# Expert gathers regrouped by head, lists built between dots, and the combine split into four column groups

## The chip, the cores and the metric

The kernel runs on one core of a Trainium2 chip, as one launch, with all data in fp32. The metric is the device time in microseconds (us), the median of three runs. The profile is one execution of the same program, taken by the hardware profiler. TensorE is called PE, VectorE DVE, ScalarE ACT, GpSimd POOL and SyncE SP, as in the profile.

## The reference, cut to what matters

One layer of a decoder runs over 256 prompt tokens and 32 sample tokens. After two mixers and an output projection come the PEER experts, where most of the time goes:

```python
def peer(h, w_q, sub_keys, u, v):
...
        q = (hb @ w_q).reshape(PEER_BLOCK, PEER_HEADS, 2, PEER_HALF)
        s = jnp.einsum('thcd,hcnd->thcn', q, sub_keys).astype(jnp.float32)
        sv, si = lax.top_k(s, PEER_TOPK)
        cand = (sv[:, :, 0, :, None] + sv[:, :, 1, None, :]).reshape(PEER_BLOCK, PEER_HEADS, kk)
...
        fv, fpos = lax.top_k(cand, PEER_TOPK)
        eidx = jnp.take_along_axis(cidx, fpos, axis=-1)
        wts = jax.nn.softmax(fv, axis=-1)
        act = jax.nn.gelu(jnp.einsum('thkd,td->thk', u[eidx], hb).astype(jnp.float32), approximate=False)
        return jnp.einsum('thk,thkd->td', (wts * act).astype(hb.dtype), v[eidx])
```

Each of the 288 tokens picks 16 experts in each of 8 heads, so 128 rows of `u` and 128 rows of `v`, 1024 floats each. `u` and `v` lie side by side in one table, so that one expert is one row of 8 KB, one token needs 1.0486 MB, and all of them 302 MB. The row of the token is multiplied with each `u` row and summed (the dot), passed through gelu, weighted, and the `v` rows are added up by these factors (the combine).

## The kernel before

The tokens are three tiles: A and B, 128 prompt tokens each, and C, the 32 sample tokens (with 16 meta tokens in the mixers). The PEER part takes them in the order C, A, B. All queues are written out by hand; engines meet by semaphores.

Ahead of the experts, PE projects the merged mixer rows by `w_out` for C, A and B in this order (L748), then turns the normalized rows, computes the queries of C (L777: 32 rows by 512 columns), its scores (L789), and the queries and scores of A (L512, L799). DVE finds the best 16 keys of each half, the best 16 sums and the expert numbers of a head ("routing") in steps; the routing of C is done at once, that of A and B in steps between the dots of the tile before.

The experts run token by token, with eight slots `uv` of 128 rows, one row per partition:

- POOL (`token`) copies the token's 128 expert numbers into `islot`, makes a one-hot matrix, waits until the token eight places ahead has been combined, and issues the gather (L453).
- PE (`spread_row`) copies the token's row to all 128 partitions with four one-pass matmuls of 512 columns (L836, L837: a high and a low part, two halves), into one of two pairs of PSUM banks.
- DVE (`dot`) multiplies that with the 128 `u` rows and sums (L1558).
- ACT (`weigh_experts`) makes the gelu and a 128x128 matrix `wz` that has the 128 factors in the token's column and zeros elsewhere.
- PE (`combine`) multiplies `wz` with the 128 `v` rows and adds the result into the tile's two banks: two fp32 matmuls of 128x512, which the chip runs as four passes (L844). On PE a token's combine stands behind the spreading of the token two places later.

For C the row copy contracts over 32 rows, for A and B over 128.

Of the kernel before, what the change touches and what calls it, by code (L numbers as in the profile page):

```python
# [15 lines left out]
P = 128  # L16
D = 1024
# [15 lines left out]
FLOOR = -3.0e38  # L33

# [15 lines left out]
           reset=NT, hsel=AH, batch=DEC_B * SAMP, batch_rows=DEC_B, iota=TOPK, spot=255)  # L50
# [4 lines left out]
CST_COLS = _n  # L55


def shape_constants():
# [34 lines left out]
    c["spot"][:, 127] = 1.0  # L93
    return np.concatenate([c[k] for k in CST], 1)


def psum_jobs():
# [25 lines left out]
    jobs += [(f"wo{n}.{t}", "v") for t in ORDER for n in range(2)]  # L123
    jobs += [(f"h2T{C}.{half}", "v") for half in range(2)] + [("kk0", "v"), ("kk1", "v")]
    jobs += [("pqs0", "a"), ("pqs1", "a"), ("pqsT", "a"), ("pss", "a")]
    jobs += [(f"h2T{t}.{half}", "a") for t in (A, B) for half in range(2)]
    for i in range(5):
        jobs += [(f"pq{h}", "a") for h in range(2 * i, 2 * i + 2) if i < 4]
        jobs += [(f"ps{A}.{i - 1}", "a")] * (i > 0)
# [13 lines left out]
UNITS += [("wo0", "wo0.1"), ("wo1", "wo1.1"), ("wq0", "pq3"), ("wq1", "pq7")]  # L143
# [3 lines left out]
PLACE = (0, 1, 6, 7, 2, 3, 4, 5)  # L147
LIST_AHEAD = (1, 2, 0)
SUM_BANK = (4, 6, 4)
LATE_BANK = 7  # L150
LIST_BANK = (None, 6, 4)
GROUP0 = {C: 0, A: OUTS[C] // NS, B: (OUTS[C] + OUTS[A]) // NS}


def hybrid_step(nc, x_prompt, x_sample, cache_k, cache_v, state_gla, meta_tokens, g_mix, w_in, w_gate_up, b_gate,
                sinks, g_gla, w_a, w_b, w_out, g_ffn, w_pq, sub_keys, peer_uv, g_final, cst_in,
                y_prompt, y_sample, nk_prompt, nv_prompt, ns_prompt, nk_sample, nv_sample, ns_sample):
    with ExitStack() as ctx:
        def sb(name, shape, dt=F32):
            return ctx.enter_context(nc.sbuf_tensor(name, shape, dt))  # L160

        def overlay(room, *variants):

            found, most = {}, 0
            for variant in variants:
                with ExitStack() as turn:
                    for name, shape, *dt in variant:
                        found[name] = turn.enter_context(nc.sbuf_tensor(name, shape, *(dt or [F32])))
                most = max(most, sum(int(np.prod(v[1][1:])) for v in variant))
            sb(room, [P, most])  # L170
            return found

        def sem(name):
# [5 lines left out]
        cst = sb("cst", [P, CST_COLS])  # L179
        x = sb("x", [P, 3, D])  # L180
        hT = sb("hT", [P, KT, NT])
        gvec = sb("gvec", [19, P])
        gT = sb("gT", [P, 19])
        gffn = sb("gffn", [P, D])
        stat = sb("stat", [P, 4, 4])

        o1 = overlay("room_ring", [("ring", [P, RING, 4096]), ("mT", [P, KT, NT]), ("yaT", [P, AG, NT]),
                                   ("ybT", [P, BH, NT])], [("uv", [P, NS, 2 * D])])
        ring, mT, yaT, ybT, uv = (o1[k] for k in ("ring", "mT", "yaT", "ybT", "uv"))

        mixer = [("qkv", [P, 3, 768]), ("qT", [P, AG, NT]), ("kz", [P, AKV, NT]), ("kTs", [P, SAMP]),
                 ("kcT", [P, DEC_B, P]), ("vc", [P, DEC_B, P]), ("sinkb", [P, AH]), ("sinkr", [P, 1]),
                 ("sinkt", [P, AH]), ("soft", [P, 6, AH]), ("softs", [P, 6, 2]), ("qs", [P, 2, P]),
                 ("qzs", [P, DEC_B, P]), ("pss", [P, 2, 160]), ("pz", [P, 2, 4 * P]), ("pnT", [SAMP, 2, P]),
                 ("ya", [P, 512]), ("vb", [P, 3, 512]), ("gate", [P, BH, NO]),
                 ("wgu", [RANK, 256]), ("lrT", [RANK, NT]), ("eb", [P, 2, NT]), ("bcum", [P, 2, NT]),
                 ("kt", [P, 2, NT]), ("ket", [P, 2, NT]), ("qh", [P, BH, NT]), ("atm", [P, 2, BH, P]),
                 ("ats", [SAMP, BH, SAMP]), ("ke", [P, 3, 2, P]), ("s0", [P, 2, DEC_B, BV]), ("oss", [P, 3, 4, BH])]
        m = {}
        with ExitStack() as mixers:  # L200
            for name, shape in mixer:
                m[name] = mixers.enter_context(nc.sbuf_tensor(name, shape, F32))

            with ExitStack() as turn:
                m["kc"] = turn.enter_context(nc.sbuf_tensor("kc", [P, DEC_B, P], F32))
            m["st"] = mixers.enter_context(nc.sbuf_tensor("st", [P, 5, 2, BV], F32))

            for variant in ([("hrow", [P, 3, D])],
                            [("ropet", [P, 10, 2 * ROPE]), ("so", [P, 2, P]), ("sm", [P, AH, 256]),
                             ("pT", [P, AH, 2, P])],  # L210
                            [("qsz", [P, BH, DEC_B, SAMP]), ("vblk", [SAMP, DEC_B, BV]), ("yb", [P, 3, 512]),
                             ("sga", [P, 2, NT])]):
                with ExitStack() as turn:
                    for name, shape in variant:
                        m[name] = turn.enter_context(nc.sbuf_tensor(name, shape, F32))
        (qkv, qT, kz, kTs, kcT, vc, sinkb, sinkr, sinkt, soft, softs, qs, qzs, pss, pz, pnT, ya, vb, gate, wgu,
         lrT, eb, bcum, kt, ket, qh, atm, ats, ke, s0, oss) = (m[k] for k, _ in mixer)
        kc, st, hrow, ropet, so, sm, pT, qsz, vblk, yb, sga = (m[k] for k in (
            "kc", "st", "hrow", "ropet", "so", "sm", "pT", "qsz", "vblk", "yb", "sga"))

        vbT = sm[:, 0:5, :].rearrange("p h k -> p (h k)")[:, 0:BH * NT].rearrange("p (h n) -> p h n", h=BH)
        h2hi = sb("h2hi", [P, 3, D], F32R)
        h2lo = sb("h2lo", [P, 3, D], F32R)
        h2 = sb("h2", [P, 2, D])
        h2c = sb("h2c", [P, D])
        keys = sb("keys", [P, PH, P])
        kbd = sb("kbd", [P, PH, 2 * PK])
        qp = sb("qp", [P, PH, NO])
        sc = sb("sc", [P, 3, PH, 2 * PK])
        gfin = sb("gfin", [P, D])  # L230

        pqrow = sc[0:SAMP, B, 0:4, :].rearrange("r h n -> r (h n)")
        less = sb("less", [P, 2, 2, PK])
        sv = sb("sv", [P, 2, 2, TOPK])
        si = sb("si", [P, 2, 2, TOPK], U32)
        sif = sb("sif", [P, 2, TOPK])
        cand = sb("cand", [P, 2, TOPK * TOPK])
        cand2 = sb("cand2", [P, 2, TOPK * TOPK])
        fv = sb("fv", [P, PH, TOPK])
        fpos = sb("fpos", [P, 2, TOPK], U32)  # L240
        fij = sb("fij", [P, 2, TOPK], U32)
        fijf = sb("fijf", [P, 2, TOPK])
        pick = sb("pick", [P, 2, TOPK, TOPK])
        eij = sb("eij", [P, 2, TOPK])
        turned_s = sb("turned_s", [P, SAMP])
        route = sb("route", [P, 2, PH, TOPK])
        wsum = sb("wsum", [P, 2, PH])
        onehot = [sb(f"onehot{s}", [P, P], F32R) for s in range(NS)]
        wz = [sb(f"wz{s}", [P, P]) for s in range(NS)]
        islot = [sb(f"islot{s}", [P, 1], I32) for s in range(NS)]  # L250
        dots, acts = sb("dots", [P, NS]), sb("acts", [P, NS])
        idxT = sb("idxT", [P, NO], I32)
        wT = sb("wT", [P, NO])

        h2hold = [h2[:, 0, :], h2[:, 1, :], h2c[:, :]]

        def C_(name):
# [12 lines left out]
        router_landed = sem("router_landed")  # L270
# [23 lines left out]
        x2_ready = sem("x2_ready")  # L294
        h2_high, h2_split = sem("h2_high"), sem("h2_split")
        kbd_ready = sem("kbd_ready")
        fv_ready, w_exp, routed = sem("fv_ready"), sem("w_exp"), sem("routed")
        late_scored, late_kept = sem("late_scored"), sem("late_kept")
        lists_turned, listed, weights_listed = sem("lists_turned"), sem("listed"), sem("weights_listed")
        idx_copied, onehot_ready = sem("idx_copied"), sem("onehot_ready")  # L300
        spread, dotted, factored, wz_ready, combined = (sem(k) for k in ("spread", "dotted", "factored", "wz_ready",
                                                                       "combined"))
        acc_read = sem("acc_read")
# [17 lines left out]


        w_in_v = w_in[0].rearrange("(k p) n -> p k n", p=P)

        def slot(unit, k):
            s = UNIT_AT[unit] % RING
            return ring[:, s, :].rearrange("p (k n) -> p k n", k=k)
# [24 lines left out]
        def unit_ready(eng, unit):  # L352
            eng.wait_ge(unit_landed[UNIT_AT[unit] % RING], landed_at[unit])

        def held(eng, value):

            return value if isinstance(value, int) else eng.snap(value)
# [4 lines left out]
        def _(sp):  # L362
            for dst, src in ((gvec[0:8, :], g_mix[0].rearrange("(k p) -> k p", p=P)),
                             (gvec[8:16, :], g_ffn[0].rearrange("(k p) -> k p", p=P)),
                             (gvec[16:18, :], b_gate[0].rearrange("(k p) -> k p", p=P)), (gvec[18:19, :], g_gla)):
                sp.dma_start(dst, src).then_inc(gains_landed, 16)
            sp.dma_start(x[:, A, :], x_prompt[0, 0:128, :]).then_inc(x_in[A], 16)
            sp.dma_start(x[:, B, :], x_prompt[0, 128:256, :]).then_inc(x_in[B], 16)
            sp.dma_start(x[0:SAMP, C, :], x_sample.rearrange("b t d -> (b t) d")).then_inc(x_in[C], 16)
            sp.dma_start(x[SAMP:SAMP + META, C, :], meta_tokens).then_inc(x_in[C], 16)  # L370
            for n, (unit, _) in enumerate(UNITS):
                if unit == "wq1":
# [34 lines left out]
            for i in range(3):  # L407
                sp.wait_ge(y_out[i], 16)
# [1249 lines left out]
```

## Time and profile before

| | |
|---|---|
| median of three runs | 1160.28 us (1159.3 to 1160.76) |
| span of the profiled execution, first to last instruction | 1158.2 us |
| what lies around the span (median less span) | 2.1 us |
| PE busy | 1126.9 us, 97% of the span |
| DVE, ACT, POOL busy | 579.9, 374.4 and 429.0 us |
| first gather issued, first dot | 351.1 us, 368.9 us |
| last row of results made | 1155.0 us |

The times in the views count from the span's start. Two stretches are to be kept apart: up to about 350 us, with mixers, projections and the routing of C, and from there on the 288 tokens.

### The profile page before, as it was taken

What the parts mean: (1) busy time and instruction counts of PE and PEld (TensorE: products, weight loads), DVE (VectorE), ACT (ScalarE), POOL (GpSimd) and SP (SyncE); (2) the same over time, 40 slices, a digit from 0 to 9 for tenths busy, and PEclk for the clock granted to TensorE, in tenths of its full rate; (3) what the DMA queues carried; (4) which work ended last, traced back from release to release, by engine and by line L of the source; (5) the groups of instructions that cost most, each with busy time, mean ns of one, the idle gap of its engine ahead of it and who ended that gap; (6) DMA issues with size and microseconds to landing.
All of it is one profiled execution on the core that took longest, in us unless ns stands there. A gap on an engine that the chain in (4) does not pass through costs nothing.

```text
span 1158.2 us, 15740 instructions
## 1 busy us (share of the span) xinstructions
PE 1126.9 (97%) x3828; PEld 676.3 (58%) x3828; DVE 579.9 (50%) x1420; ACT 374.4 (32%) x1073; POOL 429.0 (37%) x893
## 2 busy tenths in 40 slices
PE   6999999999999999999999999999999999999997
PEld 4677777674457444555555555555555555555553
DVE  2133242321357996666666666654544444444443
ACT  2142221100122334433333333354433333333333
POOL 4000000000214544555555555555555545555550
PEclk9999789999999999999999999999999999999999
DMA  9624020536207899999999999999999999999992
GB/s 315 218 81 144 0 74 2 145 104 191 72 1 291 320 333 325 380 403 395 395 375 413 398 366 420 400 393 389 404 407 399 396 364 400 419 388 402 396 392 116
DMA packets 69147, 342.42 MB, mean 296 GB/s; under 512 B 8611, under 2 KB 20486, under 8 KB 32230
## 3 DMA queue, kind: packets, MB, share of 16 engines
q0 software_dynamic: 42496, 306.67, 67.7%
q1 hardware_dynamic: 26614, 35.30, 9.6%
q8 instruction: 18, 0.29, 0.1%
q14 instruction: 19, 0.16, 0.0%
HBM read 339.43 MB, written 3.54 MB: 296 GB/s over the span
## 4 chain that ended last, share of the span: by engine, by line
PE 84%; ACT 1%; DVE 0%; issue 0%; ACTq 0%; DVEq 0%
PE ps L844 43%; PE ps L836 12%; PE ps L837 12%; PE ps L512 6%; PE ps L748 4%; PE ps L726 1%; PE ps L732 1%; PE ps L777 1%; PE ps L707 1%; PE ps L740 1%; PE ps L799 1%; PE ps L694 0%; PE ps L697 0%; ACT hT L895 0%; ACT sc L895 0%
## 5 line engine op out<-in xcount | busy, mean ns | idle before, releaser
L844 PE MATMUL ps<-uv,wz 128*128 128x512 f32 x1152 | 545.9, 596 | 0.0
L1558 DVE CUSTOM_DVE_ANT_0 uv<-ps,uv 128x1024 f32<-128x1024 f32 x288 | 352.0, 1223 | 314.3 <-PE ps L837 307.8
L453 POOL DMA_INDIRECT uv<-in_peer_uv,islot x288 | 279.9, 972 | 372.0 <-PE ps L844 357.5
L836 PE MATMUL ps<-h2hi,onehot 128*128 128x512 f32 (+1 forms) x576 | 332.7, 578 | 1.3 <-issue 0.7
L844 PEld LDWEIGHTS ps<-uv,wz 128*128 128x128 f32 x1152 | 216.6, 190 | 172.8 <-issue 148.8
L837 PE MATMUL ps<-h2lo,onehot 128*128 128x512 f32 (+1 forms) x576 | 228.7, 397 | 0.0
L1061 ACT ACTIVATE acts<-dots 128x1 f32<-128x1 f32 x288 | 58.4, 203 | 460.6 <-DVE dots L1558 460.5
L836 PEld LDWEIGHTS ps<-h2hi,onehot 128*128 128x128 f32 (+1 forms) x576 | 108.4, 188 | 96.6 <-issue 67.4
L512 PE MATMUL ps<-hT,ring 128*128 128x288 f32 (+3 forms) x656 | 163.8, 407 | 0.8 <-ACT hT L895 0.8
L837 PEld LDWEIGHTS ps<-h2lo,onehot 128*128 128x128 f32 (+1 forms) x576 | 108.5, 188 | 74.9 <-issue 61.0
L512 PEld LDWEIGHTS ps<-hT,ring 128*128 128x128 f32 (+1 forms) x656 | 122.8, 189 | 36.3 <-issue 3.3
L1063 ACT ACTIVATE wz<-wz,acts 128x128 f32<-128x128 f32 x288 | 115.8, 402 | 9.3
L1058 ACT ACTIVATE wz<-cst,wT 128x128 f32 (+1 forms) x288 | 114.9, 399 | 9.1 <-issue 7.5
L436 POOL MEMSET kbd<- 128x2048 f32 x1 | 1.8, 1804 | 243.6 <-DVE mT L1376 243.6
L445 POOL CAST onehot<-cst 128x128 fp32r (+1 forms) x288 | 87.1, 302 | 0.0
L444 POOL COPY islot<-idxT 128x1 int32 (+1 forms) x288 | 58.9, 204 | 31.1 <-DVE idxT L1547 25.7
L748 PE MATMUL ps<-ring,mT 128*128 128x512 f32 (+1 forms) x96 | 41.6, 594 | 1.1 <-DVE mT L1376 1.1
L748 PEld LDWEIGHTS ps<-ring,mT 128*128 128x128 f32 (+1 forms) x96 | 15.5, 163 | 26.8 <-issue 25.2
L1374 DVE TENSOR_TENSOR sga<-ps,sga 128x288 f32<-128x288 f32 x8 | 3.7, 458 | 41.5 <-PE ps L732 41.5
L1558 DVE DVE_READ_ACCUMULATOR2_ANT dots<- 128x1 f32 x288 | 23.8, 82 | 0.0
L1015 ACT ACTIVATE sga<-ps 128x288 f32<-128x288 f32 x8 | 3.3, 410 | 61.8 <-PE ps L512 61.8
L1404 DVE TENSOR_TENSOR x<-x,ps 128x512 f32<-128x512 f32 (+1 forms) x6 | 4.1, 685 | 30.8 <-PE ps L748 30.8
(269 smaller groups left out, 658.8 us busy)
## 6 DMA issues: line engine op xcount, KB each, us to landing
ring<-in_w_in SPq DMA_DIRECT2D x6, 2048.0 KB, 11.0
ring<-in_w_in SPq DMA_DIRECT2D x5, 1024.0 KB, 5.5
uv<-in_peer_uv,islot POOLq DMA_INDIRECT x288, 7.1
ring<-in_w_out SPq DMA_DIRECT2D x2, 2048.0 KB, 8.0
ring<-in_w_peer_q SPq DMA_DIRECT2D x2, 2048.0 KB, 7.8
ring<-in_w_branch_a SPq DMA_DIRECT2D x8, 256.0 KB, 6.6
ring<-in_w_branch_b SPq DMA_DIRECT2D x4, 512.0 KB, 7.5
x<-in_x_prompt SPq DMA_DIRECT2D x2, 512.0 KB, 4.6
```

The lines of the kernel that those rows point to most:

```text
L444: pool.tensor_copy(islot[s][:, :], idxT[:, bass.ds(col, 1)]).then_inc(idx_copied, 1)
L445: pool.tensor_copy(onehot[s][:, :], ident[:, bass.ds(row, 1)].broadcast_to([P, P])).then_inc(onehot_ready, 1)
L453: pool.indirect_dma_start(uv[:, PLACE[s], :], None, peer_uv, bass.IndirectOffsetOnAxis(ap=islot[s][:, 0:1], axis=0)).then_inc(uv_landed[s] ...
L512: ins = pe.matmul(bank[0:n, 0:width], w[:, k, c0:c0 + n], hT[:, k, 0:width], start=(k == 0), stop=(k == KT - 1))
L748: ins = pe.matmul(bank[0:r, :], mT[:, k, COL[t]:COL[t] + r], w[:, k, :], start=(k == 0), stop=(k == KT - 1))
L836: pe.matmul(out, onehot[s][0:r, :], h2hi[0:r, t, cols], start=True, stop=False)
L837: ins = pe.matmul(out, onehot[s][0:r, :], h2lo[0:r, t, cols], start=False, stop=True)
L844: ins = pe.matmul(ps[:, SUM_BANK[i] + n, :], wz[s][:, :], uv[:, PLACE[s], D + 512 * n:D + 512 * n + 512], start=first, stop=last, skip_gro ...
L1058: act.activation(wz[s][:, :], spot[:, bass.ds(place, P)], ACT.Copy, scale=wT[:, bass.ds(row + COL[t], 1)]).then_inc(factored, 1)
L1061: act.activation(acts[:, s:s + 1], dots[:, s:s + 1], ACT.Gelu).then_inc(factored, 1)
L1063: act.activation(wz[s][:, :], wz[s][:, :], ACT.Copy, scale=acts[:, s:s + 1]).then_inc(wz_ready, 1)
L1558: dve.tensor_tensor_reduce(u, row_on_all, u, 1.0, 0.0, ALU.mult, ALU.add, dots[:, s:s + 1]).then_inc(dotted, 1)
```

## The change

A gather now holds 16 picks of **one head** for **eight tokens** instead of all picks of one token. A unit is 32 such gathers: unit 0 is all 8 heads of C, units 1 to 4 are the head pairs of A, and 5 to 8 those of B. So there are still 288 gathers of 128 rows. The row copy takes its eight tokens with a constant matrix `e4` that contracts over 32 rows (one of four row strips); `wz` has 32 columns, and the combine is four matmuls of 256 columns whose outputs lie in the four strips of 32 partitions: strip c holds columns 256c to 256c+255 of 32 tokens. `islot`, the one-hot matrices and both POOL copies per gather are gone; the lists of a unit come from a small matmul (`spread_lists`). `w_out` and the queries of C are computed in the same four strips, ahead of A and B; A's and B's projections run while DVE routes C. Queries and scores of a head pair are PE work between tokens, and the routing of unit n runs in 14 steps behind the dots of gathers 16(n-1) to 16(n-1)+13. Loops are written out. The final normalization works on quarters of rows; its sums over a row come from one more small matmul (`fq`), and each tile's result leaves in four transfers instead of one.

```diff
-            def combine(i, tk, g, s, first, last):
-                pe.wait_ge(wz_ready, tk + 1)
-                pe.wait_ge(uv_landed[s], 16 * (g + 1))
-                for n in range(2):
-                    ins = pe.matmul(ps[:, SUM_BANK[i] + n, :], wz[s][:, :], uv[:, PLACE[s], D + 512 * n:D + 512 * n + 512],
-                                    start=first, stop=last, skip_group_check=True)
-                ins.then_inc(combined, 1)
+            def combine(q):
...
+                pe.wait_ge(wz_ready, q + 1)
+                pe.wait_ge(uv_landed[s], 16 * (q // NS + 1))
+                bank, c0 = SUM_BANK[t] + part // 2, part % 2 * 256
+                for c in range(4):
+                    ins = pe.matmul(ps[32 * c:32 * c + 32, bank, c0:c0 + 256], wz[s][:, :],
+                                    uv[s][:, D + 256 * c:D + 256 * c + 256],
+                                    start=opens, stop=True, skip_group_check=True)
+                ins.then_inc(combined, 1)
...
+            def spread_rows(q):
...
+                lanes = slice(32 * j, 32 * j + 32)
...
+                if q >= 2:
+                    pe.wait_ge(dotted, q - 1)
+                for n in range(2):
+                    cols = slice(512 * n, 512 * n + 512)
+                    out = ps[:, 2 * (q % 2) + n, :]
+                    pe.matmul(out, e4[lanes, g % 4, :], high[t][lanes, cols], start=True, stop=False)
+                    ins = pe.matmul(out, e4[lanes, g % 4, :], low[t][lanes, cols], start=False, stop=True)
+                ins.then_inc(spread, 1)
...
+            def quarters_of(unit, job, rows):
...
+                for k in range(KT):
+                    for c in range(4):
+                        c0 = (c % 2) * 256
+                        ins = pe.matmul(bank[32 * c:32 * c + 32, 0:256], rows[:, k, :], w[c // 2][:, k, c0:c0 + 256],
+                                        start=(k == 0), stop=(k == KT - 1))
...
+            for q in range(2):
+                spread_rows(q)
+            for q in range(NQ):
+                if q + 2 < NQ:
+                    spread_rows(q + 2)
+                combine(q)
...
+                if q in WORK_Q:
+                    work(WORK_Q[q])
...
+            def gather(q):
...
+                if q >= NS:
+                    pool.wait_ge(combined, q - NS + 1)
...
+            for q in range(5):
+                gather(q)
+            need(pool, f"wo1.{B}")
+            pool.wait_ge(rows_normed, 4)
+            split(1, A, h2[:, 0, :])
+            for q in range(5, NS):
+                gather(q)
...
+            for q in range(NQ):
+                dot(q)
+                n = q // 16 + 1
+                if n < N_UNITS and q % 16 < 14:
...
+                    route_step(n, q % 16)
```

The program's order shows the moves. First PE from the last mixer projection on. Before (L748 is `w_out`, L777 and L789 the queries and scores of C, L512 and L799 those of A, L836 the first row copy):

```order
L732 MATMUL ps<-ybT,ring 128x288 x4
L748 MATMUL ps<-ring,mT 32x512 x16
L748 MATMUL ps<-ring,mT 128x512 x32
L760 MATMUL ps<-cst,h2c 128x32 x8
L768 MATMUL ps<-cst,keys 128x128 x8
L777 MATMUL ps<-ring,hT 32x512 x16
L783 MATMUL ps<-cst,sc 128x32 x8
L789 MATMUL ps<-kbd,qp 32x256 x8
L760 MATMUL ps<-cst,h 128x128 x16
L512 MATMUL ps<-hT,ring 128x256 x32
L799 MATMUL ps<-kbd,qp 128x256 x2
```

With the change (L789 is now `quarters_of`, L820 the scores of C, L777 `w_out` of A and of B, L828 the lists of C, L850 and L858 the queries and scores of A's first two heads):

```order
L760 MATMUL ps<-ybT,ring 128x288 x4
L789 MATMUL ps<-ring,mT 32x256 x32
L798 MATMUL ps<-cst,keys 128x128 x8
...
L813 MATMUL ps<-cst,pqc 128x128 x2
L820 MATMUL ps<-kbd,qpc 32x256 x8
L777 MATMUL ps<-ring,mT 128x512 x16
L828 MATMUL ps<-cst,lists 128x16 x4
L777 MATMUL ps<-ring,mT 128x512 x16
L838 MATMUL ps<-cst,h_117 128x128 x8
L850 MATMUL ps<-hT,wq_116 128x128 x16
L858 MATMUL ps<-kbd,qp 128x256 x2
```

C's scores now come behind C's own projections alone; A's and B's `w_out` and two heads of A stand between them and the first row copy.

Second, one token on PE, before (the row copy of the token two places later, then the combine):

```order
L836 MATMUL ps<-h2hi,onehot 128x512
L837 MATMUL ps<-h2lo,onehot 128x512
L836 MATMUL ps<-h2hi,onehot 128x512
L837 MATMUL ps<-h2lo,onehot 128x512
L844 MATMUL ps<-uv,wz 128x512 x2
```

and with the change, in tile A, at a place where a unit's lists follow:

```order
L890 MATMUL ps<-h2hi,e_142 128x512
L891 MATMUL ps<-h2lo,e_142 128x512
L890 MATMUL ps<-h2hi,e_142 128x512
L891 MATMUL ps<-h2lo,e_142 128x512
L910 MATMUL ps<-uv_156,wz_153 32x256 x4
L828 MATMUL ps<-cst,lists 128x16 x4
```

The row copy has the same four matmuls, over 32 rows; the combine has four of 256 columns in place of two of 512, and units' work stands behind some of them.

Third, DVE between dots (L1648 is the dot and the reading of its sum). With the change, two of the steps that stand behind a dot:

```order
L1648 ISA uv_155,dots<-ps,uv_155 128x1024
L1648 ISA dots 128x1
L1526 MAX fv<-cand 128x8 x2
L1648 ISA uv_156,dots<-ps,uv_156 128x1024
L1648 ISA dots 128x1
L1528 MAX_INDEX fpos<-fv,cand 128x8 x2
```

Before, in tile C, a dot was followed by up to ten operations of a head:

```order
L1558 ISA uv,dots<-ps,uv 128x1024
L1558 ISA dots 128x1
L1438 MAX sv<-sc 128x8 x2
L1440 MAX_INDEX si<-sv,sc 128x8 x2
L1442 MATCH_REPLACE less<-sv,sc 128x128 x2
L1444 MAX sv<-less 128x8 x2
L1445 MAX_INDEX si<-sv,less 128x8 x2
```

The steps are smaller and are spread over the first 128 gathers.

## Rows read from the trace of the kernel before

**Rows 1.** The page: busy time, share of the span and instructions of each engine.

```profile
PE 1126.9 (97%) x3828; PEld 676.3 (58%) x3828; DVE 579.9 (50%) x1420; ACT 374.4 (32%) x1073; POOL 429.0 (37%) x893
```

**Rows 2.** Lines by form, 850 to 1100 us: count, then busy us, mean ns, idle before, releaser.

```profile
L844 PE MATMUL ps<-uv,wz 128*128 128x512 f32 x379 | 178.2, 592 | 0.0
L1558 DVE CUSTOM_DVE_ANT_0 uv<-ps,uv 128x1024 f32<-128x1024 f32 x95 | 116.3, 1224 | 135.0 <-PE ps L837 135.0
L453 POOL DMA_INDIRECT uv<-in_peer_uv,islot x95 | 91.4, 962 | 119.8 <-PE ps L844 118.0 <-issue 1.2 <-PE ps L837 0.6
```

**Rows 3.** Timeline of one token of tile A on PE: start, us, engine, line.

```profile
702.22 0.80 PE L836 MATMUL ps<-h2hi,onehot 128*128 128x512 f32 x1
...
703.56 1.88 PE L844 MATMUL ps<-uv,wz 128*128 128x512 f32 x4
...
704.87 0.80 PE L836 MATMUL ps<-h2hi,onehot 128*128 128x512 f32 x1
```

**Rows 4.** Windows: length, busy us by engine, granted clock, DMA share, GB/s.

```profile
360.00:370.00 10.00, 8.95 (x40) 7.09 (x38) 5.25 (x17) 3.53 (x6) 5.12 (x12) 1.00 1.02 424
...
670.00:680.00 10.00, 10.00 (x32) 5.79 (x31) 6.62 (x21) 3.81 (x12) 5.80 (x13) 1.00 0.78 281
...
690.00:700.00 10.00, 10.00 (x31) 5.54 (x31) 6.88 (x17) 3.12 (x12) 5.57 (x12) 1.00 1.01 424
...
800.00:900.00 100.00, 100.00 (x303) 57.12 (x302) 49.00 (x80) 40.84 (x119) 52.27 (x114) 1.00 1.01 401
900.00:1000.00 100.00, 100.00 (x303) 56.89 (x301) 46.84 (x76) 36.94 (x112) 52.90 (x114) 1.00 0.98 391
```

**Rows 5.** The tile `uv`, gathers from issue to landing, 800 to 900 us, then 380 to 470.

```profile
DMA to landing us min/median/max: 7.1/8.0/8.9
...
DMA to landing us min/median/max: 5.4/5.9/8.1
```

**Rows 6.** Timeline of one token of tile C: PE weight loads, and what ended the idle time.

```profile
416.08 0.18 PEld L836 LDWEIGHTS ps<-h2hi,onehot 32*128 32x128 f32 x1 [0.76 <-POOL onehot L445]
...
417.20 0.30 PEld L844 LDWEIGHTS ps<-uv,wz 128*128 128x128 f32 x2 [0.36 <-issue]
...
419.11 0.18 PEld L836 LDWEIGHTS ps<-h2hi,onehot 32*128 32x128 f32 x1 [0.76 <-POOL onehot L445]
```

**Rows 7.** Timeline of PE, 262 to 376 us: projections, C's queries and scores, first row copy.

```profile
273.03 41.58 PE L748 MATMUL ps<-ring,mT 128*32 128x512 f32 x96 [1.11 <-DVE mT L1376]
...
316.17 13.92 PE L777 MATMUL ps<-ring,hT 128*32 128x512 f32 x32
...
331.68 1.09 PE L789 MATMUL ps<-kbd,qp 128*32 128x256 f32 x16 [0.47 <-ACT qp L895]
...
335.51 14.08 PE L512 MATMUL ps<-hT,ring 128*128 128x256 f32 x64 [0.84 <-ACT hT L895]
...
367.59 0.46 PE L836 MATMUL ps<-h2hi,onehot 32*128 32x512 f32 x1 [0.73 <-issue]
```

**Rows 8.** Timeline of DVE, 325 to 376 us: C's routing from first to last, first dot.

```profile
333.49 0.87 DVE L1438 MAX8 sv<-sc 128x8 f32<-128x128 f32 x4 [12.78 <-ACT sc L895]
...
347.17 0.69 DVE L1486 TENSOR_TENSOR pick<-pick,sif 128x512 f32<-128x512 f32 x1
...
349.72 0.18 DVE L1547 CAST idxT<-turned_s 128x32 int32<-128x32 f32 x1
...
368.89 1.22 DVE L1558 CUSTOM_DVE_ANT_0 uv<-ps,uv 128x1024 f32<-128x1024 f32 x1 [4.71 <-issue]
```

**Rows 9.** Timeline of POOL: the first gather, and the first one that takes over a slot.

```profile
351.05 1.03 POOL L453 DMA_INDIRECT uv<-in_peer_uv,islot  x1 [0.67 <-issue]
...
375.83 0.96 POOL L453 DMA_INDIRECT uv<-in_peer_uv,islot  x1 [5.85 <-PE ps L844]
```

**Rows 10.** DMA issues: KB each, median us to landing.

```profile
ring<-in_w_peer_q SPq DMA_DIRECT2D x2, 2048.0 KB, 7.8
```

**Rows 11.** The chain that ended last, where the tokens end.

```profile
1149.57 1.23 DVE x L1566
```

More of the change, by code:

```diff
@@ L158, in hybrid_step, with row_bytes, place @@
     with ExitStack() as ctx:
[L159 to L171, printed above, removed]
+        def row_bytes(shape):
+            return -(-4 * int(np.prod(shape[1:])) // 32) * 32
+        def place(at, *tensors):
+            found = []
+            for name, shape, *dt in tensors:
+                found.append(nc.alloc_sbuf_tensor_at(name, shape, *(dt or [F32]), offset=at))
+                at += row_bytes(shape)
+            assert at <= SB_END, (tensors[-1], at)
+            return found, at
         def sem(name):
@@ L352, in unit_ready @@
         def unit_ready(eng, unit):
+            if unit == "wq1":
+                return eng.wait_ge(wq1_landed, 16)
             eng.wait_ge(unit_landed[UNIT_AT[unit] % RING], landed_at[unit])
[L355 to L357 removed]
         block = ctx.enter_context(nc.Block())
@@ L480, in _ @@
+            split(0, C, h2nat)
+            for q in range(5):
[5 more added lines that the diff above has]
+                gather(q)
+            pool.wait_ge(rows_normed, 5)
+            split(2, B, h2[:, 1, :])
+            for q in range(NS, NQ):
+                gather(q)
         @block.tensor
@@ L784, in _ @@
-            close(ins)
-            need(pe, "pqsT")
+            bank = open_("sqC")
+            pe.wait_ge(c_ssq, 1)
+            close(pe.matmul(bank[:, 0:1], C_("quad"), cstat[:, 0:1], start=True, stop=True))
+            bank = open_("hTC")
+            pe.wait_ge(c_normed, 1)
+            for m in range(2):
+                ins = pe.transpose(bank[:, m * P:m * P + P], h2q[:, m * P:m * P + P], ident)
+            close(ins)
+            need(pe, "hTC")
+            quarters_of("wq", "pqC", htc)
@@ new lines, in head_queries @@
+            def head_queries(bank, n):
+                t, h0 = TILE_OF[n], 2 * ((n - 1) % 4)
+                unit, w = f"wq{h0 // 4}", slot(f"wq{h0 // 4}", KT)
+                unit_ready(pe, unit)
+                need(pe, f"h2T{t}.1")
+                for hh in range(2):
+                    c0 = (h0 + hh) % 4 * P
+                    for k in range(KT):
+                        ins = pe.matmul(bank[:, hh * P:hh * P + P], w[:, k, c0:c0 + P], hT[:, k, COL[t]:COL[t] + P],
+                                        start=(k == 0), stop=(k == KT - 1))
+                return ins
@@ new lines, in head_scores @@
+            def head_scores(bank, n):
+                h0 = 2 * ((n - 1) % 4)
+                for hh in range(2):
+                    ins = pe.matmul(bank[:, hh * 256:hh * 256 + 256], qp[:, n % 2, hh, :], kbd[:, h0 + hh, :],
+                                    start=True, stop=True)
+                return ins
+            for n in range(2):
+                out_rows(A, n)
+            close(spread_lists(open_("list0"), 0))
+            for n in range(2):
+                out_rows(B, n)
+            turn_rows(1, A)
@@ new lines, in work @@
+            def work(job):
+                i, bank = WORK_AT[job], WORK[WORK_AT[job]][3]
+                for earlier in WORK[i - 1::-1] if i else ():
+                    if earlier[3] == bank:
+                        work_need(pe, earlier[0])
+                        break
+                out, n = work_bank(job), int(job[-1])
+                if job.startswith("pq"):
+                    ins = head_queries(out, n)
+                elif job.startswith("ps"):
+                    work_need(pe, f"pq{n}")
+                    ins = head_scores(out, n)
+                elif job.startswith("list"):
+                    ins = spread_lists(out, n)
+                else:
+                    t = ORDER[n]
+                    pe.wait_ge(acc_read, n + 1)
+                    pe.wait_ge(fin_ssq, n + 1)
+                    ins = pe.matmul(out[:, 0:QUARTERS[t]], C_("quad"), fst[:, t, 0, 0:QUARTERS[t]], start=True, stop=True)
+                ins.then_inc(work_filled, 1)
@@ L1065, in final_squares, with quarter_rows @@
+            def quarter_rows(t, part):
+                if part == 0:
+                    act.wait_ge(h2_split, 2 + t)
+                for c in range(4):
+                    ins = act.activation(xq[t][32 * c:32 * c + 32, part, :],
+                                         x[32 * part:32 * part + 32, t, 256 * c:256 * c + 256], ACT.Copy)
+                if part == 3:
+                    ins.then_inc(xq_ready, 1)
             def final_squares(i):
-                r, t = OUTS[ORDER[i]], ORDER[i]
+                t = ORDER[i]
@@ new lines, in route_step @@
+            def route_step(n, step):
+                since(links[0])
+                if step < 5:
+                    best_keys(n, step)
+                elif step < 11:
+                    best_sums(step - 5)
+                    if step == 10:
+                        since(links[0])
+                        weights_begin()
+                elif step < 13:
+                    for stage in range(6):
+                        numbers(step - 11, stage)
+                else:
+                    weights_end(n)
@@ new lines, in _, with dot @@
+            bank = drains("list0")
+            ins = take_list(0, bank)
+            release(ins, "list0")
+            need(dve, "list0")
+            dve.engine_nop().then_inc(weights_listed, 1)
+            norm_rows(1, A)
+            add_out(2, B, 0)
+            add_out(2, B, 1)
+            row_mean(2, B)
+            norm_rows(2, B)
+            def dot(q):
+                s = q % NS
+                dve.wait_ge(spread, q + 1)
+                dve.wait_ge(uv_landed[s], 16 * (q // NS + 1))
+                rows = ps[:, 2 * (q % 2):2 * (q % 2) + 2, :]
+                u = uv[s][:, 0:D].rearrange("p (a b) -> p a b", a=2)
+                dve.tensor_tensor_reduce(u, rows, u, 1.0, 0.0, ALU.mult, ALU.add, dots[:, s:s + 1]).then_inc(dotted, 1)
```

867 lines of the change are left out of this document (407 added, 460 removed).

## The prediction

> **What bounds the kernel now.** I read the busy shares first: PE is busy for 97% of the span [rows 1], so PE sets the pace, and the question is what takes its place. In the lines of 850 to 1100 us the combine (L844) had no idle time ahead of it, while DVE's dots waited 135.0 us and POOL's gathers 118.0 us for PE [rows 2]. In the timeline of one token the same matmul comes again after 2.65 us [rows 3]. Of that the combine is four passes of 512 columns; C's queries show what such a pass takes, 13.92 us for 32 of them, 0.435 us each [rows 7]. So combine 1.74 us, row copy 0.91 us. In tile C the pitch is 3.03 us (416.08 to 419.11) although the columns are the same: the row copy contracts over 32 rows there, and PE's weight loads stand idle for 0.76 us ahead of it and 0.36 us behind it [rows 6]. I take the difference, 0.38 us, as the price of going to a 32-row shape and back, once per token.
>
> Next I looked at the gathers. In the windows the DMA share is 0.98 to 1.01 at 391 to 401 GB/s from 800 us on, so DMA is close behind PE. Whether it can go faster is seen where it has a backlog: 424 GB/s while the first eight gathers were in flight, and 424 GB/s again at 690 us, shortly after a gap at 670 us [rows 4]. A gather is 1.0486 MB, so that is 2.47 us against PE's 2.65 us. From issue to landing a gather took 8.0 us, 5.9 us in tile C [rows 5]: at a pitch of 2.65 us that is three gathers in flight, of eight slots.
>
> **The change on PE, per gather.** The four row-copy matmuls keep their columns: 0.91 us, now always over 32 rows, so the 0.38 us of tile C is paid by all 288. The combine becomes eight passes of 256 columns and 32 output columns. One after the other they are 8 x 0.2175 = 1.74 us, as before. The trace has this very shape: C's scores, 16 passes of 128x32 by 256 columns into four strips of 32 partitions, took 1.09 us in all [rows 7], where 16 x 0.2175 = 3.48 us would be the sum. So four strips run side by side, four passes deep (0.87 us) with 0.22 us of fill. The combine, two passes deep, is 0.44 us, with the fill 0.66 us. I take 0.55 us; the bounds are 0.44 and 1.74 us. PE per gather: 0.91 + 0.38 + 0.55 = 1.84 us.
>
> The Trainium skill speaks against this shape ("TensorEngine Tiling (Array Packing)", section "Key Properties"): changing the tiling mode drains TensorE, and each gather does that twice. The idle times of tile C agree with it; the page has no price, and by the row it is the 0.38 us already in the sum.
>
> PE's extra work per unit: queries of two heads for 128 tokens are a quarter of the 64 passes that take 14.08 us (4 heads, the 256 tokens of A and B) [rows 7]: 3.5 us; scores 1 us, lists about 1 us as an estimate from the 1.09 us row. That is 5.5 us per 16 gathers while routing lasts, 0.34 us per gather: 2.2 us in the first 128 gathers, 1.84 us after.
>
> **On DVE.** The dot stays: 1.22 us [rows 2], with the reading of its sum 1.31 us. C's routing, two heads in one go, took from 333.49 to 349.90 us [rows 8], 16.4 us; a unit's routing is the same, plus a multiplication of 128x512 (0.69 us, as the one at 347.17 [rows 8]) and two small copies, 17.6 us. Over 16 gathers: 1.31 + 1.10 = 2.41 us for gathers 0 to 127, then 1.31 us.
>
> **On POOL and ACT.** A gather's issue is 0.96 us [rows 2] and nothing else is left per gather; ACT's three small operations take the place of three others. Both are far under 2.4 us and cost nothing while the eight slots hold landed rows; without that cover the chain from dot to the next gather of the slot shows: 368.89 to 375.83 us [rows 8, 9], 6.9 us. With it, 8 x 2.5 - 6.9 us leaves 13 us for a transfer that takes 5.4 us unqueued [rows 5]: DMA always has a backlog.
>
> **So DMA becomes the bound**, 2.2 and 2.41 us being under its 2.47 us. I take 420 GB/s, a little under the two windows with a backlog, 2.497 us per gather; the bounds are 424 GB/s (2.473 us) and the 398 GB/s that the long windows average (2.635 us).
>
> The Trainium skill has a lower ceiling ("DMA: Bandwidth & Descriptors", section "Where 436 GB/s comes from"): about 358 GB/s of HBM per core binds loads into SBUF, though its own 16 MB load reached 425. By 358 a gather would be 2.93 us and the end some 120 us later. The windows of 391 to 401 GB/s over 100 us each contradict it here, so it gets no chance below.
>
> **Ahead of the tokens.** Before, `w_out` of C began at 273.03 us [rows 7]. Now C's part is 8 x 4 strips side by side, 8 x 0.435 = 3.5 us, and its normalization some 5 us; neither ends last, since `wq1`, issued behind `wq0` at about 273 us, must land first: 2 MB took 7.8 us [rows 10], two together I estimate at 15 us, 288 us. Queries in strips 3.5 us (13.92 us before), then as before from the end of L777 to DVE's first maximum, 330.1 to 333.5 us, 3.4 us: 294.9 us. Routing 16.4 us, two additions of A's rows between its steps (0.7 us each), a wait of about 1 us for PE's first half of A's `w_out` (41.58/6 = 6.9 us [rows 7]), list product and lists 2 us: 315.8 us. First gather 1.2 us later, as from 349.9 to 351.05 [rows 8, 9]: 317 us, 34 us earlier. But only five slots are free then. PE goes on with B's `w_out`, 13.9 us behind the lists: 329.2 us, and the row copy stands behind all this in PE's order: turning A, queries and scores of A's first heads (4.5 us), turning B, whose square sum ACT takes only behind the copies of those scores. I estimate 13 us for this tail from the same operations, bounds 9 and 20 us: first row copy at 342 us, against 367.59 us [rows 7]. The five gathers and the three behind them land under it, so their early start is worth little beyond this.
>
> **The sum.** First row copy 342; dot 1.3 us later; the first gather that takes over a slot was issued 6.9 us behind the first dot, now 1.2 us less for the combine: 349. It lands at 354.4 us (5.4 us). 279 more x 2.497 = 696.6 us: 1051. Last dot, factors and combine 3 us: 1054. The tail took 8.6 us from L1566 at 1149.57 us [rows 11] to the span's end; now square sums in four pieces (1 us), one more matmul and its reading (0.6 us), four products for one (0.2 us) and four output transfers issued one behind the other (1.3 us): 11.7 us. Span 1065.8 us, with the 2.1 us around it **1068 us**, against 1160.28.
>
> **Rivals.**
> - *DMA has no more to give.* If 398 GB/s is what scattered rows sustain and the 424 of a window is only the emptying of queues, then 279 x 2.635 = 735 us: 1106 us. For it: the DMA share is 1.0 already. Against: the latency of 5.9 to 8.0 us, where a saturated queue would fill all eight slots, and 424 behind the gap.
> - *DVE's order binds in the first half.* 2.41 us is 97% of DMA's pitch, steps of 3 us stand between dots, each dot needs a row copy that stands behind a combine and sometimes 3.5 us of queries. At 2.75 us for 128 gathers it is 32 us more: 1100 us.
> - *The four strips do not overlap in the combine* (other accumulation, other moving rows than in C's scores). Then PE is at 3.03 us per gather as in tile C: 288 x 3.03 + 8 x 5.5 = 917 us from 342 us, with 3, 11.7 and 2.1 us 1276 us, slower by a tenth. It decides from the gather pitch at which the end stays at 1158.2 us: (1158.2 - 342 - 14.7)/288 = 2.78 us, a combine of about 1.3 us once the 0.15 us of mean unit work is counted. Against it stands the 1.09 us row, same shape, type and strips.
> - *The early work gains nothing* because `wq1` or the lists come later: first row copy at 368 us as before, 1094 us.
>
> **Chances.** Forecast with its spread of rates 0.62, DMA at 398 GB/s 0.13, DVE's order 0.12, strips one after the other 0.06, early work lost 0.05, other 0.02. A difference under 0.2% can't be told from none here. Faster 0.92, same 0.01, slower 0.07. The range reaches from the best rate and an earlier start (279 x 2.473 = 690 us, first row copy at 338 us, and a tail of 9 us instead of 11.7: 1054, with 7 us for a quicker `wq1`: 1046) to the first three rivals' single cases: 1046 to 1112 us. The likeliest case alone holds 1054 to 1088 us.
>
> **What would show it.** Right: the four combine matmuls together under 0.7 us; PE with idle time put down to DMA or DVE; DMA at 415 to 424 GB/s for hundreds of us; gathers from issue to landing 12 us or more; first gather near 317 us, first row copy near 342 us. Wrong: combine matmuls 0.43 us apart, one after the other; latency still at 8 us with DVE never waiting (DVE binds); a DMA rate under 405 GB/s although six gathers wait.

## The result and the profile after

The change made the kernel slower: 1254.04 us (median of four runs, 1251.83 to 1254.62) against 1160.07 us for the kernel before on the same chip, a ratio of 1.0808 with a 95% interval of 1.0793 to 1.0823. The prediction, 1068 us with 0.92 on faster, was wrong.

The page of the changed kernel, first the busy times with their shares of the span, then TensorE's granted clock in 40 slices of the span:

```profile
PE 1176.8 (94%) x5236; PEld 641.5 (51%) x5236; DVE 594.8 (48%) x1468; ACT 360.8 (29%) x1136; POOL 298.3 (24%) x318
PEclk9998889998866757667576655555555555555555
```

PE is busier in all (1126.9 us in [rows 1]), although each gather was to cost it less. The second row says why: from a third of the span on the granted clock lies between 0.5 and 0.8, and in the last 17 slices at 0.5, the lower of TensorE's two levels, 1.2 GHz in place of 2.4. In [rows 4] it was 1.00 throughout.

The windows (length, busy us by engine with counts, granted clock, DMA share, GB/s), first behind the first recovery, then in the long stretch at the end:

```profile
368.00:384.00 16.00, 14.79 (x104) 8.09 (x103) 12.74 (x34) 7.76 (x20) 6.04 (x7) 0.99 0.72 270
900.00:1000.00 100.00, 100.00 (x401) 44.78 (x404) 40.83 (x67) 27.01 (x99) 31.16 (x34) 0.50 0.98 349
```

From 700 us on PE has next to no idle time at 0.50, and DMA gets 342 to 349 GB/s, less than the 391 to 401 of [rows 4]. Before 700 us the same pattern comes back: some 14 to 17 us at full clock, then 34 to 41 us at half. Each recovery begins in a block of queries, 128x128 matmuls (L850). The last of these blocks began at 680.00 us, the last stretch at full clock ended at 696 us, and the 544 us from there to the last combine have none.

The falls have something in common too: from 340 us on, each comes within 2 us behind an idle time of PE. The first of them follows a wait of 3.67 us; the granted clock was 0.50 from 344.4 us on, ahead of the first row copy at 345.64 us, so the token work had no part in it. The seven after it come behind waits of 0.93 to 1.43 us for a dot on DVE. PE's rows round the second fall (in brackets the idle time before the row and what ended it):

```profile
382.15 0.64 PE L910 MATMUL ps<-uv,wz 128*32 128x256 f32 x8
384.22 0.50 PE L890 MATMUL ps<-h2hic,e 32*128 32x512 f32 x1 [1.43 <-DVE dots L1648]
...
385.34 1.08 PE L910 MATMUL ps<-uv,wz 128*32 128x256 f32 x8
```

The combine takes 0.64 us ahead of the wait and 1.08 us just behind it: the clock has halved in between.

PE's timeline of one gather at either level (start, us, engine, line, operation): the first two rows at 1.00, the last two at 0.50. Records of a group that follow each other directly are put together, and modelled ends overlap, so the pitch is read from start to start.

```profile
370.95 0.64 PE L910 MATMUL ps<-uv,wz 128*32 128x256 f32 x8
...
372.64 0.64 PE L910 MATMUL ps<-uv,wz 128*32 128x256 f32 x8
```

```profile
900.31 1.08 PE L910 MATMUL ps<-uv,wz 128*32 128x256 f32 x8
...
903.32 1.08 PE L910 MATMUL ps<-uv,wz 128*32 128x256 f32 x8
```

At full clock a gather takes PE 1.69 us, and the eight passes of the combine 0.64 us: the strips do run side by side. At half clock it takes 3.01 us, more than the 2.65 us of [rows 3].

Ahead of the tokens nearly all came as forecast: the first row copy began at 345.64 us, where 342 was predicted.

And from issue to landing a gather took, from 800 to 900 us:

```profile
DMA to landing us min/median/max: 5.4/5.6/7.4
```

That is below the 8.0 us of [rows 5]: no backlog, so DMA is not the bound. PE is, by its clock.

### The profile page after: what moved, and what is told of

Same layout as the page of the kernel before. It is cut to its first block, busy times and chain, and to the rows that moved or that the text cites. A ratio compares the mean times of both kernels' runs of the same rounds, so it can differ in the third digit from the quotient of the medians.

```text
span 1252.1 us, 14967 instructions
## 1 busy us (share of the span) xinstructions
PE 1176.8 (94%) x5236; PEld 641.5 (51%) x5236; DVE 594.8 (48%) x1468; ACT 360.8 (29%) x1136; POOL 298.3 (24%) x318
## 4 chain that ended last, share of the span: by engine, by line
PE 76%; DVE 6%; issue 3%; DMA 1%; ACT 1%; DVEq 0%; ACTq 0%; SPq 0%
PE ps L890 23%; PE ps L910 20%; PE ps L891 17%; PE ps L540 4%; PE ps L850 3%; PE ps L777 2%; PE ps L828 1%; PE ps L754 1%; PE ps L760 1%; DMA wq<-in_w_peer_q 1%; DVE pick L1571 1%; DVE pick L1574 1%; DVE eij L1576 1%; DVE uv L1648 1%; PE ps L735 1%
## 5 line engine op out<-in xcount | busy, mean ns | idle before, releaser
L1648 DVE CUSTOM_DVE_ANT_0 uv<-ps,uv 128x1024 f32<-128x1024 f32 x288 | 351.8, 1224 | 391.5 <-PE ps L891 391.1
L490 POOL DMA_INDIRECT uv<-in_peer_uv,idx x288 | 273.3, 949 | 639.9 <-PE ps L910 591.0
L890 PE MATMUL ps<-h2hi,e 32*128 32x512 f32 x512 | 347.0, 678 | 15.6 <-DVE dots L1648 15.6
L891 PE MATMUL ps<-h2lo,e 32*128 32x512 f32 x512 | 306.2, 598 | 0.0
L910 PE MATMUL ps<-uv,wz 128*32 128x256 f32 x2304 | 293.3, 600 | 0.4 <-ACT wz L1133 0.4
L890 PEld LDWEIGHTS ps<-h2hi,e 32*128 32x128 f32 x512 | 148.7, 290 | 227.1 <-issue 174.9
L891 PEld LDWEIGHTS ps<-h2lo,e 32*128 32x128 f32 x512 | 160.4, 313 | 24.4
L910 PEld LDWEIGHTS ps<-uv,wz 128*32 128x32 f32 x2304 | 56.4, 136 | 175.4 <-issue 166.0
L540 PE MATMUL ps<-hT,ring 128*128 128x288 f32 (+2 forms) x528 | 135.6, 414 | 0.0
L1133 ACT ACTIVATE wz<-cst,acts 128x32 f32<-128x32 f32 x288 | 92.5, 321 | 9.4
L1130 ACT ACTIVATE acts<-acts,wT 128x1 f32<-128x1 f32 x288 | 84.9, 295 | 9.4
L777 PE MATMUL ps<-ring,mT 128*128 128x512 f32 x64 | 29.6, 623 | 0.0
L1648 DVE DVE_READ_ACCUMULATOR2_ANT dots<- 128x1 f32 x288 | 23.9, 83 | 0.0
L828 PE MATMUL ps<-cst,lists 128*128 128x16 f32 x72 | 17.0, 376 | 7.2 <-DVE lists L1596 7.2
L828 PEld LDWEIGHTS ps<-cst,lists 128*128 128x128 f32 x72 | 16.0, 328 | 14.5 <-issue 14.5
```

The costliest lines, as they stand in the source:

```text
L490: pool.indirect_dma_start(uv[s][:, :], None, peer_uv, bass.IndirectOffsetOnAxis(ap=idx[:, u, at:at + 1], axis=0)).then_inc(uv_landed[s], 16)
L540: ins = pe.matmul(bank[0:n, 0:width], w[:, k, c0:c0 + n], hT[:, k, 0:width], start=(k == 0), stop=(k == KT - 1))
L777: ins = pe.matmul(bank[0:r, :], mT[:, k, COL[t]:COL[t] + r], w[:, k, :], start=(k == 0), stop=(k == KT - 1))
L828: ins = pe.matmul(bank[:, 16 * k:16 * k + 16], lists[:, k].rearrange("p i k -> p (i k)"), C_("gcol"), start=True, stop=True)
L890: pe.matmul(out, e4[lanes, g % 4, :], high[t][lanes, cols], start=True, stop=False)
L891: ins = pe.matmul(out, e4[lanes, g % 4, :], low[t][lanes, cols], start=False, stop=True)
```

## The experiments

The theory after the result: the chip halves TensorE's clock because row copy and combine both use only a quarter of the array, 32 rows in one, strips of 32 columns in the other. Rivals: the new order, POOL's pace or the gaps in PE's work do it; one of the two shapes does it alone, whatever stands beside it.

**Row copy over 128 rows in A and B.** POOL makes a 128x128 pattern of ones per gather in place of the constant one; C keeps its 32 rows.

```diff
-                lanes = slice(32 * j, 32 * j + 32)
+                lanes = slice(0, OUTS[t])
+                pe.wait_ge(e4_ready, q + 1)
...
+                pool.tensor_copy(e4[:, q % 4, :].rearrange("p (r k) -> p r k", k=TOPK),
+                                 ident[:, row:row + 8].unsqueeze(2).broadcast_to([P, 8, TOPK])).then_inc(e4_ready, 1)
```

> The row copy of tiles A and B contracts over 128 rows again: POOL makes a 128x128 one-hot matrix per gather in the 2 KB that the constant matrix had; tile C keeps its 32 rows, everything else is the changed kernel. Same passes and columns on PE, 0.3 us more per gather on POOL. Theory (shapes): PE lost its clock since row copy and combine together use a quarter of the array each; with full rows the granted clock is above 0.9 from tile A on, PE needs about 1.7 to 1.9 us per gather, DMA sets a pitch near 2.5 us: 1075 to 1100 us. Rival (gaps): the clock falls because PE waits for dots and gathers whatever the shape; then it stays between 0.5 and 0.7 and the time at 1200 to 1255 us. Rival (combine): the 32-column combine alone costs the clock: granted clock 0.5 after tile A's last queries, about 1250 us.

Measured: 1090.09 us, ratio to before 0.9406 (0.9387 to 0.9424). Its windows, in C's gathers and later:

```profile
345.00:360.00 15.00, 15.00 (x56) 7.72 (x56) 11.24 (x43) 5.17 (x16) 5.43 (x8) 0.50 0.55 197
...
900.00:1000.00 100.00, 70.38 (x491) 33.51 (x489) 49.90 (x81) 32.94 (x121) 51.13 (x82) 1.00 1.01 426
```

C, still in 32 rows beside POOL's new copies, starts at 0.50, as in the changed kernel; from 446 us to 1000 us, with A and B, the granted clock is 0.99. So it isn't POOL's pace that helps.

**Row copy over 128 rows in all tiles.** The kernel just shown, and C's rows get 96 rows of zeros below them.

```diff
-        (h2hic, h2loc), _ = place(mt_at + row_bytes([P, KT, NT]), ("h2hic", [SAMP, D], F32R), ("h2loc", [SAMP, D], F32R))
+        (h2hic, h2loc), _ = place(mt_at + row_bytes([P, KT, NT]), ("h2hic", [P, D], F32R), ("h2loc", [P, D], F32R))
...
-                lanes = slice(32 * j, 32 * j + 32)
+                lanes = slice(0, P)
```

> As the kernel with full rows for A and B, and tile C's rows too lie in 128 rows, of which 96 are zero, so that every row copy contracts over 128 rows. Theory (shapes): tile C's 32 gathers keep the clock as well, 10 to 20 us below the other: 1060 to 1085 us. Rivals as there: no difference from it, 1200 us or more.

Measured: **1072.0 us** (four runs, 1069.98 to 1072.83), ratio to before 0.9252 (0.9236 to 0.9267), faster than both kernels. Windows, landing (750 to 1000 us), and one gather on PE:

```profile
400.00:500.00 100.00, 87.03 (x587) 47.56 (x586) 91.66 (x266) 46.74 (x140) 51.66 (x80) 0.93 1.01 426
...
900.00:1000.00 100.00, 70.08 (x483) 33.85 (x484) 49.47 (x82) 33.51 (x123) 50.87 (x81) 1.00 1.01 426
```

```profile
DMA to landing us min/median/max: 13.9/15.5/17.8
```

```profile
850.38 0.48 PE L904 MATMUL ps<-h2hi,e 128*128 128x512 f32 x1 [0.70 <-DVE dots L1661]
...
852.84 0.47 PE L904 MATMUL ps<-h2hi,e 128*128 128x512 f32 x1 [0.70 <-DVE dots L1661]
```

Now the kernel is what the prediction described: a pitch of 2.46 us at 426 GB/s, gathers with a backlog, PE idle for 0.70 us in each gather. PE has gaps here in each gather and runs at full clock, and had next to none in the changed kernel while it ran at half: gaps alone don't explain the loss.

But they stand ahead of it. This kernel's clock falls too, eight times between its first row copy and 1000 us, each time within 7 us of a wait of 1.7 to 2.5 us; but it is back after 3.4 to 6.8 us, and other waits as long have no fall behind them. One such fall, in tile B, where no query block follows (the wait, a combine at half clock, the next one at full clock):

```profile
888.16 0.47 PE L904 MATMUL ps<-h2hi,e 128*128 128x512 f32 x1 [1.72 <-DVE dots L1661]
...
889.47 1.08 PE L924 MATMUL ps<-uv,wz 128*32 128x256 f32 x8
...
892.50 0.64 PE L924 MATMUL ps<-uv,wz 128*32 128x256 f32 x8
```

So with full rows the token work itself brings the clock back; in the changed kernel, from 696 us on, the token work ran for 544 us without doing so.

**Other work on the full array.** The changed kernel with a matmul of 128x128 ahead of each row copy, of 256 and of 512 columns, with no use but to occupy the array; the row copy overwrites its result.

```diff
+                pe.matmul(ps[:, 2 * (q % 2), 0:256], ident, cst[:, 0:256], start=True, stop=True)
```

> The changed kernel with one more matmul ahead of each row copy: 128x128 by 256 columns in fp32 into the bank that the copy overwrites, 0.21 us at full clock; the output doesn't change. Theory (shapes): full-array work holds the clock up although there is more of it; above 0.9, PE about 2.1 us per gather, DMA binds: 1075 to 1110 us. Rival (gaps): more work leaves smaller gaps, but half a clock stays where PE has none, 3.01 us plus 0.6 us per gather: about 1420 us. The same number would come if this much full-array work is too little.

> The changed kernel with one product of 128x128 by 512 columns in fp32, whose result is overwritten, ahead of each row copy. Theory that full-array work holds the clock if there is enough of it (some 0.9 of about 2.6 us here): clock 0.93 or more, PE or DMA the bound at 2.5 to 2.75 us per gather, 1080 to 1160 us. If the narrow products take the clock whatever stands beside them: 0.50, about 3.01 + 1.74 + 0.4 = 5.1 us per gather, 1700 to 1800 us.

Measured, one run each: 1540.29 us with 256 columns, 1214.58 us with 512. The windows of 900 to 1000 us, 256 columns first:

```profile
900.00:1000.00 100.00, 100.00 (x337) 44.63 (x338) 29.57 (x48) 19.64 (x72) 22.71 (x25) 0.50 0.74 252
```

```profile
900.00:1000.00 100.00, 100.00 (x510) 40.35 (x506) 45.21 (x74) 29.62 (x109) 33.11 (x36) 1.00 0.99 380
```

With twice the useless work the kernel is 326 us faster, because from 385 to 863 us, and again in the window shown, the clock is at 1.00; a gather takes 2.75 us there (combines at 902.24 and 904.99 us). It comes out above the expected 1080 to 1160 us: the pitch lies at the end of the expected range, the unit work comes on top, and the first windows are still at 0.50. So the narrow products don't take the clock whatever stands beside them. But this filler didn't bring it back at once: from 345.6 to 378.6 us PE was busy without a break at 0.50, until the first query block; a later fall, at 866 us behind a wait of 1.64 us, was over at 877 us without such a block.

The kernel with 256 columns is slower than its rival's 1420 us: at half clock a gather takes 4.17 us (combines at 901.79 and 905.96 us), 1.16 us more than without the filler, where 0.6 was expected. The filler stands in the trace as two matmuls of 256 columns, and 0.21 us at full clock was the price of one.

**Combine over the full width, row copy in 32 rows.** A constant matrix stands in for the factors, two matmuls of 128x128 by 512 as before the change.

```diff
-                for c in range(4):
-                    ins = pe.matmul(ps[32 * c:32 * c + 32, bank, c0:c0 + 256], wz[s][:, :],
-                                    uv[s][:, D + 256 * c:D + 256 * c + 256],
+                for n in range(2):
+                    ins = pe.matmul(ps[:, bank, :], ident, uv[s][:, D + 512 * n:D + 512 * n + 512],
```

> The changed kernel with the combine back at 128 columns: two matmuls of 128x128 by 512 with the identity in place of the factors (the output is wrong by that, the waits stay). The row copy keeps 32 rows. Theory (shapes, both needed): as in tile C of the kernel before the clock is 1.0, PE's pitch 3.03 us: 1265 to 1285 us. Rival: the 32-row copy alone costs the clock: 0.5, a pitch of 5.5 us or more, above 1900 us.

Measured, one run: 1278.37 us. The window of 900 to 1000 us:

```profile
900.00:1000.00 100.00, 100.00 (x263) 44.26 (x263) 40.56 (x66) 27.52 (x101) 31.16 (x33) 0.99 0.96 339
```

The clock stays, and a gather takes 3.04 us (combines at 901.85 and 904.89 us), as a token of tile C did in [rows 6]. A fall in this kernel, at 898 us behind a wait of 1.64 us, was over 3.4 us later. So 32 rows alone don't cost the clock.

**Half the array: row copy over 64 rows, or combine in two strips of 64 columns.** The first is the kernel with full rows with

```diff
-                lanes = slice(0, P)
+                lanes = slice(0, P) if t == C else slice(64 * (g // 8), 64 * (g // 8) + 64)
```

> As the all-full-rows kernel, but the row copy of tiles A and B contracts over 64 rows, half of the array's height (C keeps 128). Theory that the clock is lost only where both products fill a quarter of the array: half is enough, granted clock 0.93 or more in 500:1000, DMA stays the bound at 2.46 us per gather, 1065 to 1085 us. Rival, that anything less than the full height loses it beside the 32-column combine: C as in the all-full kernel, then stretches of 0.50 with 3.0 us per gather for the 256 gathers of A and B, 1215 to 1250 us.

the second the changed kernel with

```diff
-                for c in range(4):
...
+                for n in range(2):
+                    ins = pe.matmul(ps[64 * n:64 * n + 64, bank, :], ident[:, 0:64], uv[s][:, D + 512 * n:D + 512 * n + 512],
```

> The changed kernel with its row copy over 32 rows, and the combine in two strips of 64 columns by 512 instead of four of 32 by 256 (a constant matrix stands in for the factors, so the output differs by that). If half the array's width is enough for the clock: 0.93 or more, PE about 2.1 us per gather, below DMA's 2.46, 1065 to 1090 us. If it is not: stretches of 0.50, there about 3.01 - 1.08 + 1.9 = 3.8 us per gather, 1380 to 1450 us.

Measured: 1232.42 us (ratio 1.0627, 1.0596 to 1.0657) and 1463.43 us (1.2619, 1.2582 to 1.2655). A window of each, 64 rows first:

```profile
900.00:1000.00 100.00, 100.00 (x402) 44.77 (x404) 40.70 (x66) 27.03 (x99) 41.25 (x67) 0.50 0.96 341
```

```profile
900.00:1000.00 100.00, 98.36 (x203) 36.76 (x203) 33.79 (x57) 24.70 (x86) 23.89 (x25) 0.50 0.79 268
```

Both lose the clock; the first theory's form, that only quarters lose it, falls. In the 64-row kernel everything but the height of one operand in A and B is as in the kernel of 1072 us. There one fall, at 431 us, came after PE had been busy for 6.56 of 6.70 us (423.9 to 430.6 us), so not every fall has a wait just ahead of it.

**Both products full, the order of the change.** The kernel with full rows, with the combine of two 128x128 matmuls shown above.

> The all-full-rows kernel with the combine back in two products of 128x128 by 512 columns (a constant matrix stands in for the factors, so the output differs by that). All of the change's order stays, both shapes are those of before. Theory: clock 0.98 or more; PE is the bound at 2.65 us per gather and 0.34 us of unit work in the first 128: 344 + 288 x 2.65 + 44 + 14 = 1165, range 1150 to 1175 us, so the reorder without the split is worth nothing or almost nothing and the split at full clock some 90 us. Rival, that unit work and reorder cost PE nothing: 1115 to 1135 us. Rival, that the new order and not the shapes takes the clock: over 1250 us.

Measured: 1163.65 us, ratio 1.0025 (1.001 to 1.0041). A window, and a gather on PE:

```profile
500.00:600.00 100.00, 100.00 (x360) 61.60 (x359) 75.25 (x224) 47.99 (x143) 43.62 (x68) 1.00 0.94 355
```

```profile
902.76 0.80 PE L904 MATMUL ps<-h2hi,e 128*128 128x512 f32 x1
...
905.40 0.80 PE L904 MATMUL ps<-h2hi,e 128*128 128x512 f32 x1
```

Full clock with the new order, also behind a wait of 1.73 us at 829 us: the order doesn't take the clock, and without the split it gains nothing. At full clock the split is worth 1163.65 - 1072.0 = 92 us.

## Why the prediction was wrong

**The step that failed** is "The change on PE, per gather": 0.91 + 0.38 + 0.55 = 1.84 us. Each term came from a row at full clock, and that the clock would stay was assumed without being named. All of PE's terms held at full clock (1.69 us measured, the combine 0.64 with its end); what failed is the clock they were taken at: a granted clock of 0.64 to 0.66 on the average from 345 to 700 us, and of 0.50 from there on. At half clock a gather takes 3.01 us, DMA's 2.46 us lies below it, and "DMA becomes the bound" falls with it.

**The cost, worked out.** 864 combine records up to 694 us make 108 gathers; the 180 left, at 3.01 us, are 542 us, and 694 + 542 = 1236 us is close to the last combine at 1240.11 us. Against 2.46 us that stretch costs 180 x 0.55 = 99 us. The rest of the difference to the kernel with full rows, 1254.04 - 1072.0 - 99 = 83 us, arose earlier, where the granted clock was 0.64 to 0.65 per 100 us: that kernel had made 143 dots by 696 us against 109, 34 more, and 34 x 2.46 = 84 us.

**The cause.** Shown: it is the shape of the products. With row copies of 128 rows (1072 us), with combines of 128 columns (1278 us), with both (1164 us) and with a 512-column filler on the full array (1215 us) the token work runs at full clock, and its falls up to 1000 us are over within 3.4 to 10.2 us, but for those in C where only A and B had 128 rows and for the first one beside the filler; with 32 or 64 rows beside strips of 32 or 64 columns, and with the 256-column filler, the clock falls and then stays at 0.50 until a block of queries, or to the end. One line apart, 64 against 128 rows makes 1232.42 against 1072.0 us. Nearly all falls in the token stretch begin behind a wait of PE, with either shape, so the shape decides above all whether the clock comes back. Not shown: whether the narrow products would keep the full clock if PE never had to wait; from 369.83 us on they ran at 1.00 for 12.96 us without a break, one product of scores (L858) among them, until the wait of 1.43 us; the fall at 431 us in the 64-row kernel speaks against it. That a wait starts a fall is read from their order in time; no run takes the waits out of the changed kernel. Not shown either: which quantity the chip goes by, whether the share of the array in use over time or only products that fill all of it. Strips that run side by side and fill the width together (0.64 us for four, against 1.74 in sequence) didn't save the clock here, but no run keeps the mean use of the array equal while it changes the shape.

The Trainium skill ("TensorE: Matmul & The Clock Gate", section "HAM oscillation — how this bites in real kernels") ties the loss of clock to gaps in which TensorE idles. The trace agrees in part: from 340 us on the falls of the changed kernel come behind waits of 0.93 to 3.67 us. It also shows a case that this doesn't cover: 0.50 with PE busy for 100.00 of 100 us.

**Point by point.**
- *Four strips side by side*: right. The rival with strips in sequence gave 1276 us, near the measured time, but by another mechanism; its 3.03 us and the measured 3.01 us agree by chance.
- *DMA can give 420 GB/s*: right where PE lets it. 426 GB/s for 600 us in the kernel with full rows, 2.46 us per gather against the 2.497 of the sum; that rival (398 GB/s, 1106 us) falls. As the bound of loads, the Trainium skill's 358 GB/s ("DMA: Bandwidth & Descriptors", "Where 436 GB/s comes from") is contradicted once more in this kernel on one core; the 425 GB/s of that page's 16 MB load is what this trace reaches.
- *Ahead of the tokens*: near. Queries waited for `wq` until 286.45 us (288 predicted), first row copy 345.64 (342).
- *DVE's order and routing*: no rival at full clock. With full rows DVE is busy for 87.69 to 91.66 of 100 us while routing lasts, and DMA still moves 426 GB/s. But the prediction priced waits for DVE's dots by their length alone; in the changed kernel the clock fell behind seven of them.
- *Unit work, 0.34 us per gather in the first 128*: in the run with both products full it fits, 1165 us expected and 1163.65 measured.
- *The sum*: 1068 us against 1072.0 us for the kernel with full rows. That kernel doesn't pay the 0.38 us of the 32-row shape, but PE isn't its bound.

## What to carry to other kernels

A duration at full clock is a price only as long as the clock stays, so a forecast for TensorE has to say what holds the clock once the shapes have changed; this one added up rows at 2.4 GHz for a mix that no row of before had held for long. A product over 32 rows that costs the same columns isn't free: contracting over all 128 rows, zeros included, made this kernel 182 us faster. Waits of 0.93 to 1.43 us stood ahead of the falls here, and how long a fall lasted depended on the work behind it, so waits that look cheap may not be. And where a lighter PE is busier than before, the granted clock of each window is the row to read first.

## What the runs showed of the hardware that was not expected

- PE busy for 540.51 of 544.05 us at a granted clock of 0.50, and before that back at 1.00 for 14 to 17 us from each block of 128x128 matmuls on.
- Falls of the clock behind waits of 0.93 to 1.43 us: over after 3.4 to 6.8 us with row copies of 128 rows, not before the next query block with 32 rows.
- More work made a kernel faster: 512 in place of 256 useless columns per gather, 1214.58 in place of 1540.29 us.
- Gathers of scattered 8 KB rows held 426 GB/s for hundreds of us, with 15.5 us from issue to landing, where 401 GB/s had been the most of a 100 us window before.
